# Layer 0 of a two-block model: another order for x, the weights, the tiles and the modulation steps

**Trace summary.** The page is one execution under the profiler, slowest core; times in us unless marked ns, Lnnn a source line. Parts: engine busy times, 40 slices in busy tenths (PEclk is TensorE's granted clock), DMA queues, the critical chain, the costliest instruction groups (busy, mean ns, idle before and its releaser), DMA issues.

```text
span 2972.8 us, 34281 instructions
## 1 busy us (share of the span) xinstructions
PE 2733.8 (92%) x14164; PEld 2181.2 (73%) x14164; DVE 1138.2 (38%) x1931; ACT 999.3 (34%) x1527; POOL 834.2 (28%) x359
## 2 busy tenths in 40 slices
PE   5997999999999889999999799986979999799996
PEld 4874878888888755678887676875756888588885
DVE  4785243223223446443223415414465111441323
ACT  3112233223222326443333335522344223443332
POOL 1220222222222220144343332210201444244442
PEclk9997999999999989999999899986979999899998
DMA  6323224223311210022222321121100223122221
GB/s 238 107 85 120 93 100 142 93 100 121 107 63 52 71 50 1 29 85 92 92 99 77 103 76 57 62 78 37 47 12 26 92 96 126 61 86 99 96 87 66
DMA packets 72283, 247.08 MB, mean 83 GB/s; under 512 B 8129, under 2 KB 8641, under 8 KB 72129
## 3 DMA queue, kind: packets, MB, share of 16 engines
q1 hardware_dynamic: 54464, 189.98, 18.9%
q10 hardware_dynamic: 17664, 54.92, 5.3%
HBM read 240.67 MB, written 4.19 MB: 82 GB/s over the span
## 4 chain that ended last, share of the span: by engine, by line
PE 85%; DVE 8%; ACT 4%; DMA 1%; issue 1%; DVEq 0%; ACTq 0%
PE psum L559 22%; PE psum L561 22%; PE psum L560 22%; PE psum L638 2%; PE psum L755 1%; PE psum L589 1%; PE psum L591 1%; PE psum L590 1%; PE psum L775 1%; PE psum L765 1%; PE psum L608 1%; PE psum L602 1%; ACT h_hi L1166 1%; PE psum L603 1%; DVE sq_sum L1736 1%
## 5 line engine op out<-in xcount | busy, mean ns | idle before, releaser
L2418 POOL TENSOR_TENSOR w_lo<-w_raw,w_hi 128x1024 fp32r<-128x1024 f32 (+2 forms) x355 | 834.0, 2353 | 2105.5 <-ACT w_hi L1140 2105.2
L559 PE MATMUL psum<-h_hi,w_hi 128*128 128x512 f32 (+1 forms) x2128 | 799.0, 375 | 8.1 <-DVE psum L1892 8.1
L560 PE MATMUL psum<-h_lo,w_hi 128*128 128x512 f32 (+1 forms) x2128 | 787.9, 370 | 0.0
L561 PE MATMUL psum<-h_hi,w_lo 128*128 128x512 f32 (+1 forms) x2128 | 787.8, 370 | 0.0
L1810 DVE SCALAR_TENSOR_TENSOR scratch<-psum,params,scratch 128x511 f32<-128x511 f32 (+3 forms) x416 | 277.3, 686 | 578.3 <-ACT scratch L1213 534.7
L1140 ACT CAST w_hi<-w_raw 128x1024 fp32r<-128x1024 f32 (+2 forms) x355 | 358.1, 1009 | 359.3 <-PE psum L561 275.6
L559 PEld LDWEIGHTS psum<-h_hi,w_hi 128*128 128x128 f32 x2128 | 401.7, 189 | 98.3 <-issue 12.4
L560 PEld LDWEIGHTS psum<-h_lo,w_hi 128*128 128x128 f32 x2128 | 401.6, 189 | 76.7 <-issue 1.9
L561 PEld LDWEIGHTS psum<-h_hi,w_lo 128*128 128x128 f32 x2128 | 401.2, 189 | 76.2
L559 PE MATMUL psum<-g_hi,w_hi 128*128 128x512 f32 (+1 forms) x704 | 259.4, 368 | 6.6 <-DVE g_lo L1834 6.6
L561 PE MATMUL psum<-g_hi,w_lo 128*128 128x512 f32 (+1 forms) x704 | 258.9, 368 | 0.0
(11 more groups left out here) (345 smaller groups left out, 3245.5 us busy)
## 6 DMA issues: line engine op xcount, KB each, us to landing
w_raw<-in_up SPq DMA_DIRECT2D x132, 512.0 KB, 3.2
mod_ring<-in_mod ACTq DMA_DIRECT2D x80, 512.0 KB, 4.3
w_raw<-in_down SPq DMA_DIRECT2D x48, 512.0 KB, 3.2
w_raw<-in_gate SPq DMA_DIRECT2D x24, 512.0 KB, 3.2
w_raw<-in_in_ab SPq DMA_DIRECT2D x20, 512.0 KB, 3.2
w_raw<-in_down_end SPq DMA_DIRECT2D x24, 384.0 KB, 3.0
mod_first<-in_mod SPq DMA_DIRECT2D x16, 512.0 KB, 15.2
w_raw<-in_xbc SPq DMA_DIRECT2D x16, 512.0 KB, 3.2
```

The lines of the kernel that those rows point to most:

```text
L559: T.matmul(to, hi[:, k, :], a_hi, start=k == 0, stop=False)
L560: T.matmul(to, hi[:, k, :], a_lo, start=False, stop=False)
L561: ins = T.matmul(to, lo[:, k, :], a_hi, start=False, stop=k == kt - 1)
L2418: G.tensor_tensor(w_lo[q][:, 0:size], raw[i % NRAW][:, 0:size], f32(w_hi[q][:, 0:size]), ALU.subtract).then_inc(*weight_lo.tick(i))
```

**Timings so far.**

| what | value |
|---|---|
| measured | 2978.67 us (2975.98 to 2982.54) |
| profiled execution | 2974.27 us, span 2972.8 us |
| busy: TensorE / VectorE / ScalarE / GpSimd | 92% / 38% / 34% / 28% |
| chain that ended last | TensorE 85%, VectorE 8%, ScalarE 4% |
| one tap of 128x798 on VectorE (line 1879) | 1048 ns, 120 of them |
| granted clock, 240 to 260 / 260 to 300 / 300 to 340 us | 0.63 / 0.76 / 1.00 |
| TensorE busy, 240 to 260 / 260 to 300 us | 4.97 of 20 / 32.75 of 40 us |

**Computes.**

```python
def conv_mixers(h, w_in, conv_a, conv_b, conv_b_bias, ln_g, ln_b, w_out):
    p = h @ w_in
    g_b, g_c, u_a, v_b, gate_b = jnp.split(p, [...], axis=-1)   # 512 channels each
    y_a = g_b * dwconv(g_c * u_a, conv_a)                       # 3 taps
    u = v_b * jax.nn.sigmoid(gate_b)
    u = dwconv(u, conv_b) + conv_b_bias                         # 31 taps
    y_b = jax.nn.silu(layernorm(u, ln_g, ln_b))
    return jnp.concatenate([y_a, y_b], axis=-1) @ w_out
...
h = modulate(rmsnorm(x, norm_mix), shift, scale)   # shift, scale: rows of silu(cond) @ w_mod + b_mod
```

**Patch.** x is loaded in two halves with a semaphore each. Of the 16 first modulation pieces, 8 (the scale's) are loaded next, then two weight pieces, then the other 8 (the shift's); the four of the first chunk now lie under h. The rounding of h waits for one half of the shift at a time. Gate tiles come ahead of value tiles, and long tiles ahead of short ones; u of tiles 1 to 3 is written to SBUF, and ScalarE copies it to the padded PSUM place when the convolution before is done. A table says how many taps VectorE takes before each operation. The three half products over ya, the variance and the modulation's steps are spread differently, and the first tile of the FFN and m below 3 of the output product take other numbers of steps.

```diff
-    IN_ORDER = tuple((kind, t) for t in range(4) for kind in ("long", "short"))
+    IN_ORDER = (("long", 0), ("long", 1), ("short", 0), ("long", 2), ("short", 1), ("long", 3), ("short", 2), ("short", 3))
+
+    TAPS_BEFORE = {("u", 1): 15, ("gc", 0): 16, ("side", 0): 0, ("y", 0): 4, ("lo", 0): 1,
+                   ("u", 2): 14, ("gc", 1): 14, ("side", 1): 1, ("y", 1): 5, ("lo", 1): 1,
+                   ("u", 3): 14, ("gc", 2): 14, ("side", 2): 1, ("y", 2): 5, ("lo", 2): 1,
+                   ("gc", 3): 15, ("side", 3): 1, ("y", 3): 2, ("lo", 3): 0}
...
# TensorE
-                pair_product((("in_ab", 12), ("in_ab", 16)), h, SEG_BOTH)
+                pair_product((("in_ab", 16), ("in_ab", 12)), h, SEG_BOTH)
...
-            for idx in (12 + t, 16 + t) if kind == "long" else (4 + t, 8 + t, t):
+            for idx in (16 + t, 12 + t) if kind == "long" else (4 + t, 8 + t, t):
...
-        steps(mod_work, 4)
-        mean_of_channels("ln_var", upad, lambda t: squared["ln", t])
-        steps(mod_work, 3)
-        banks.only(0, 6)
         begun = []
-        for m in range(NHALF):
+
+        def begin_out(m):
             begun.append((take(("out_ab", m), 2), *piece("out_ab", m)))
             half_product(begun[m], ya, 0, SEG_BOTH)
+
+        steps(mod_work)
+        begin_out(0)
+        steps(mod_work)
+        mean_of_channels("ln_var", upad, lambda t: squared["ln", t])
+        begin_out(1)
+        banks.only(0, 6)
+        steps(mod_work, 2)
+        begin_out(2)
+        steps(mod_work)
         for m in range(NHALF):
             half_product(begun[m], yb, 4, SEG_BOTH).then_inc(*product_done.tick(("out_ab", m)))
+            if m < 2:
+                steps(mod_work)
...
# ScalarE
-            act.wait_ge(*mod_made[layer, 2 * part + 1])
             for k in range(KD):
+                if between and k == 4:
+                    between()
+                if k % 4 == 0:
+                    act.wait_ge(*mod_made[layer, 2 * part + k // 4])
...
-        act.wait_ge(*x_in["all"])
         for k in range(KD):
+            act.wait_ge(*x_in[k // 4]["all"])
             square("mix0", k, xall[:, k, :], TALL)
...
+        def pad_u(t):
+            act.wait_ge(*gated["u", t])
+            act.wait_ge(*tapped["conv_b", t - 1])
+            for who, (t0, n, shift) in enumerate(u_cols):
+                S.copy(u_padded[:, t0 + shift:t0 + shift + n], upad[:, t, t0:t0 + n]
+                       ).then_inc(*evacuated.tick(("u", t) if who else ("u", t, 0)))
...
# VectorE
-            if t == 0:
-                dve.wait_ge(*cleared["u_padded"])
-            else:
-                dve.wait_ge(*tapped["conv_b", t - 1])
+            if t:
+                V.tensor_tensor(upad[:, t, 0:TALL], ps(("in_ab", 12 + t), 2)[:, 0:TALL], scratch[4], ALU.mult
+                                ).then_inc(*gated.tick(("u", t), bank=("in_ab", 12 + t)))
+                return
+            dve.wait_ge(*cleared["u_padded"])
...
+        taps = itertools.chain(*(long_convolution(t) for t in range(4)))
...
# the queue of loads
-        nc.sync.dma_start(xall, dram["x"].rearrange("k p t -> p k t")).then_inc(*x_in.tick("all", by=16))
+        for half in range(2):
+            tiles_of = slice(4 * half, 4 * half + 4)
+            nc.sync.dma_start(xall[:, tiles_of, :], dram["x"][tiles_of].rearrange("k p t -> p k t")
+                              ).then_inc(*x_in[half].tick("all", by=16))
...
+        modulation(0, 8)
         for i, (name, idx) in enumerate(pieces):
+            if i == 2:
+                modulation(8, MOD_FIRST)
```

More of the change, by code:

```diff
@@ L3 @@
+import itertools
 import numpy as np
@@ L230, in build @@
     MOD_FIRST = 16
-    mod_first = [place(f"mod_first{i}", SLOT, at=(arena if i < 12 else h_at - 48 * SLOT) + 4 * SLOT * i)
+    mod_first = [place(f"mod_first{i}", SLOT, at=(h_at if i < 4 else arena - 16 * SLOT) + 4 * SLOT * i)
                  for i in range(MOD_FIRST)]
@@ L357, in signal @@
         return signals[name]
-    params_in, consts_in, x_in = signal("params_in"), signal("consts_in"), signal("x_in")
+    params_in, consts_in = signal("params_in"), signal("consts_in")
+    x_in = [signal(f"x_in{i}") for i in range(2)]
     raw_in = [signal(f"raw_in{i}") for i in range(NRAW)]
@@ L595, in pair_product @@
         def pair_product(keys, acts, segs):
-            begun = [(key, take(key, 2), *piece(*key)) for key in keys]
-            for _, dst, hi, lo in begun:
+            begun = []
+            for key in keys:
+                dst, (hi, lo) = take(key, 2), piece(*key)
+                begun.append((key, dst, hi))
                 for k, (a_hi, _, made) in enumerate(acts):
@@ L603, in pair_product @@
                         T.matmul(dst[:, t0:t0 + n], lo[:, k, :], a_hi[:, t0:t0 + n], start=False, stop=False)
-            for key, dst, hi, _ in begun:
+            for key, dst, hi in begun:
                 for k, (_, a_lo, made) in enumerate(acts):
@@ L664, in ffn @@
                             product(*key, acts, segs, take(key, 2))
-                        if work:
+                        if work and i:
                             steps(work)
@@ L1129, in scalar_program, with casts @@
         n_cast = [0]
-        def casts(name, idx):
-            while n_cast[0] < min(number[name, idx] + NHALF, len(pieces)):
+        def casts(name, idx, ahead=NHALF):
+            while n_cast[0] < min(number[name, idx] + ahead, len(pieces)):
                 i = n_cast[0]
@@ L1156, in root, with round_modulated @@
                          bias=param("eps")).then_inc(*rooted.tick(what, bank=("norm", what)))
-        def round_modulated(what, layer, part, segs):
+        def round_modulated(what, layer, part, segs, between=None):
             if what != "mix0":
                 root(what, segs[-1][0] + segs[-1][1])
-            act.wait_ge(*mod_made[layer, 2 * part + 1])
             for k in range(KD):
+                if between and k == 4:
+                    between()
+                if k % 4 == 0:
+                    act.wait_ge(*mod_made[layer, 2 * part + k // 4])
                 for who, (t0, n) in enumerate(segs):
@@ L1215, in feed_forward @@
                                  ).then_inc(*centred.tick(key))
-                    if work:
+                    if work and t:
                         steps(work)
@@ L1235, in gated_sums @@
                     square(what, m, xall[:, m, 0:width], width)
-                if work and m >= NHALF:
+                if work and m != 2:
                     steps(work)
@@ L1253, in scalar_program @@
         mod_work = adaln(0)
-        steps(mod_work, 9)
-        casts("in_ab", 12)
+        steps(mod_work, 6)
+        casts(*pieces[0], 2)
         for q in (MOD_FIRST, MOD_FIRST + 1):
@@ L1258, in scalar_program @@
         steps(mod_work, 3)
-        round_modulated("mix0", 0, 0, SEG_BOTH)
+        round_modulated("mix0", 0, 0, SEG_BOTH, lambda: steps(mod_work, 3))
         def long_gate(t):
-            casts("in_ab", 12 + t)
             casts("in_ab", 16 + t)
@@ L1269, in long_gate @@
                          ).then_inc(*evacuated.tick(("gate_b", t), bank=("in_ab", 16 + t)))
+            casts("in_ab", 12 + t)
+        def pad_u(t):
[4 more added lines that the diff above has]
+                       ).then_inc(*evacuated.tick(("u", t) if who else ("u", t, 0)))
         def short_mixer(t):
@@ L1278, in short_mixer @@
             steps(mod_work)
+            if t in (1, 2):
+                pad_u(t + 1)
             casts("in_ab", 8 + t)
@@ L1284, in short_mixer @@
                          scale=param("conv_a", 4 + t)).then_inc(*centred.tick(("conv_a", t)))
+            if t == 0:
+                pad_u(1)
             steps(mod_work)
@@ L1296, in scalar_program @@
                 short_mixer(t)
+        casts("out_ab", 0)
+        steps(mod_work)
         for t in range(4):
-            steps(mod_work)
             act.wait_ge(*combined["centred", t])
             S.activation(upad[:, t, 0:CW], conv[:, t, :], ACT.Square).then_inc(*squared.tick(("ln", t)))
+        steps(mod_work)
         act.wait_ge(*mean_made["ln_var"])
@@ L1305, in scalar_program @@
                      ).then_inc(*rooted.tick("ln", bank="ln_var"))
-        steps(mod_work, 3)
-        casts("out_ab", 0)
+        steps(mod_work, 2)
         for t in range(4):
@@ L1757, in modulated_norm @@
             for k in range(KD):
+                if between and k % 4 == 0 and k:
+                    between()
                 for who, (t0, n) in enumerate(segs):
@@ L1867, in vector_program @@
         steps(mod_work, 6)
-        modulated_norm("mix0", "norm_mix", 0, 0, SEG_BOTH, factor, lambda: steps(mod_work, 6))
+        modulated_norm("mix0", "norm_mix", 0, 0, SEG_BOTH, factor, lambda: steps(mod_work, 3))
         V.memset(u_padded, 0.0).then_inc(*cleared.tick("u_padded"))
         def long_convolution(t):
+            if t:
+                dve.wait_ge(*evacuated["u", t])
```

(53 more changed lines are left out.)

**Estimate beforehand.** The prediction took TensorE to bound the whole kernel; savings of 4 (start), 7 (long tiles), 12 (taps) and 11 us (normalisation) summed to 34 us, giving 2944 us, between 2933 and 2957.

**Outcome.** The kernel now needs 1.4% less time.

The changed kernel takes 2933.3 us (2933.13 to 2936.2, 3 runs) against 2978.67 us: 0.9858 of it, with a 95% interval of 0.9843 to 0.9872. That is 45.4 us by the medians and 41.0 us by the two profiled spans (2972.8 and 2931.8 us); the profiled execution of the kernel before lies 4.4 us under its median, which is the difference.

What follows compares the result with a forecast made beforehand.

Steps and rivals of the forecast that it cites:

- The taps: End of the 31-tap convolution: long tiles earlier and a new table of taps save 12 of TensorE's 15 us wait.
- the doubt: Convolution taps: VectorE has about 44 us of work against 45 us of products per five tiles, tight, so 12 of 15.
- The long tiles' bank: Long input tiles: gate's product first and u through SBUF save 7 of the 8.1 us TensorE waits for VectorE.
- The layer norm's stretch: First mean to second half of output product: 47.5 us falls to about 35, 11 us net with modulation moved later.
- half products in the gaps: Normalisation: one half product runs before the variance, two under the square root and the reciprocal (4.95 us).
- a warm clock behind the taps: Normalisation: a warm TensorE clock shortens both means (8.36 and 7.14 us).
- Later stages: Stages behind the normalisation: they keep their time.
- The start: Before the input products: x squared by halves and h rounded without the second shift chunk; 4 us counted, not 8.
- The way to the other side: VectorE and ScalarE fall behind at every tile, TensorE stalls and drops its clock: 2990 us; chance of slower 0.02.

**Why the prediction was right, and where its sizes were off.**

**The main cause.** The kernel got faster because TensorE, which bounds it, stands still far less in the first 400 us, and so also keeps a higher granted clock: up to layer 1's first norm it is idle for 42.1 us instead of 76.1, and its matmuls take 9.5 us less. Four parts of the change make 42.7 of the 43.5 us by which it is ahead at layer 1: the bank of the long tiles (10.9 us), the taps (15.0), the stretch around the layer norm (10.8) and the first tile of the FFN (6.0). Each came back, or came alone, when that part alone was changed.

**The taps: counted 12 us, measured 15.0.** The prediction said that long tiles first and a table of taps let VectorE finish before TensorE, and took 3 us off because VectorE's work per five tiles seemed as long as TensorE's. With the tiles and taps alone put back in the old order, TensorE's wait was 15.04 us again, and 0 with the new order; the last tap ends at 225.8 us and the mean starts at 229.62. The step that failed is the doubt. In the changed kernel VectorE works 42.3 of 45.3 us for five tiles (145.6 to 190.9 us), where the prediction counted 44 of 45, and it had 3.8 us to spare at the end. The room was there before, in VectorE's own waits, which the prediction left out: 42 us from 60 to 260 us, 23.0 for TensorE and 19.2 for ScalarE's sigmoid, against 14.5 us from 60 to 226 us in the changed kernel. The two waits of the kernel before:

```profile
DVE psum L1903 <- PE psum L561: 23.0, 4, 6.9
DVE psum L1892 <- ACT scratch L1268: 19.2, 4, 10.6
```

**The long tiles' bank: counted 7 us, measured 10.9.** The prediction credited the waits alone (8.1 us) and took one off. Putting the gate's product ahead of the value's in the kernel before, and nothing else, made it 10.6 us faster at the channel mean and took the time to 0.9965 of it: the four waits went, and the granted clock between 180 and 220 us rose from 0.96 to 1.00. The mechanism was right, the term too small because what follows a wait was left out.

**The layer norm's stretch: counted 11 us, measured 10.8.** The net was right partly by luck. The prediction took 47.5 us from the mean to yb's product down to about 35, and gave 1.5 us back for two steps of modulation moved later. In fact it went down to 30.3 us, and the stretch behind it, up to the FFN's norm, grew from 64.3 to 70.8 us; there TensorE now also waits 2.4 us for the lower halves of yb. Of the two causes that the prediction named, half products in the gaps and a warm clock behind the taps, the second is small. Entering the stretch behind a wait of 15 us costs 1.4 us (102.4 us from the mean to the FFN's norm, against 101.1); with this stretch alone in the old order it took 112.4 us although no wait came before it. The order inside the stretch is what counts: with the old one TensorE's granted clock between the two means was 0.65, with the new one 1.00, and 7.5 of the 11.3 us are longer matmuls. The order has two parts that no run separates. One is the half products, which give TensorE work in the gaps. The other, which the prediction did not name, is the modulation's steps: four or three in a row in front of the variance and behind it made TensorE wait for pieces (5.4 us of waits by 420 us, the longest 3.4, against 1.5 us when they are spaced out), since a piece took 3.8 to 4.4 us from issue to landing in this stretch (medians before and after) and only two are under way.

**Later stages: counted 0, measured 6.0.** The prediction said that later stages keep their time. The first FFN tile no longer takes two steps of modulation, and a wait of the same kind stood there: TensorE stopped for 3.2 us for a piece at 397 us in the kernel before. From the FFN's norm to layer 1's first norm it took 619.8 us before, 613.8 us in the changed kernel, and 620.3 us with that alone put back. The step that failed is the one that took the FFN's part of the diff for neutral. The timeline of the kernel before has it:

```profile
397.08 0.64 PE L638 MATMUL psum<-mod_ring,cond_w 128*32 128x256 f32 x8 [3.18 <-DMA mod_ring<-in_mod]
```

**The start: counted 4 us, measured 0.8.** This term failed. x in halves did bring the first sums 4.1 us forward (18.68 for 22.75 us), as foreseen; the loads' new order gave it back. Two weight pieces of 512 KB go ahead of the shift's rows, and two more pieces of the modulation are asked for at 31.55 us on ScalarE's queue, while the DMA engines are fully busy (409 GB/s from 36 to 40 us). No run tells the two apart. TensorE then waits 2.57 us for the last chunk, its granted clock falls to 0.50 from 40 to 44 us (the lower of its two levels, 1.2 of 2.4 GHz), and the chunk takes 3.64 us for 1.93. With the loads, and ScalarE's steps with them, in the old order the first product started at 40.56 us instead of 46.40 and the kernel took 2926.0 us. With only ScalarE's copy of the last row moved ahead it started at 46.10 us. So the start could have won 6.7 us (47.24 to 40.56), and the new order of the loads and of ScalarE's steps took 5.8 of them. The prediction had seen that both shift chunks must be through TensorE first; it did not ask when the last one lands.

The Trainium skill, in "TensorE: Matmul & The Clock Gate", section "Loop structure matters more than you think", says that a loop with a long wait for a DMA between every two matmuls lets TensorE go cold and run them so. The trace shows the same behind a single wait: the chunk behind the 2.57 us wait took 3.64 us, the same chunk without a wait 1.93.

**The sum.** 4 + 7 + 12 + 11 = 34 us, against 0.8 + 10.9 + 15.0 + 10.8 + 6.0 - 2.5 = 41.0 us in the traces, and 45.4 us by the medians. The time lies at the very edge of the stated range, 0.3 us above its lower end, and that is luck: the bank, the taps and the FFN gave 12.9 us more than counted (3.9, 3.0 and 6.0), and only the start's loss (3.2 less than counted) kept the time inside. With the loads in the old order the kernel took 2926.0 us, below the range. The -2.5 us lie behind layer 1's first norm, within what that stretch differs from profile to profile (1981.4 to 1988.3 us). The way to the other side, VectorE and ScalarE falling behind at every tile, did not come: from 60 to 229 us TensorE was busy all the time at a clock of 1.00, and ScalarE's copy of u cost VectorE two waits, 2.2 us together, which did not reach TensorE.

**What to carry to other kernels.**

Before crediting an earlier load, list what lands after it and when its last byte is wanted: a transfer that moves ahead pushes back the ones it passes, and here the new order of loads and of ScalarE's steps took 5.8 of the 6.7 us that the start could have won. Where a ring of two slots feeds small steps, spread the steps a landing time apart; steps in a row made TensorE wait up to 3.4 us at a time in the norm's stretch and 3.2 us in the FFN. When a producer (the taps) ends late, look first at where it was idle earlier, and bring its input forward into that gap.

**What the runs showed of the hardware.**

An operation of 128x16 on VectorE, which reads two small SBUF tensors, took 2.09 us in the changed kernel where the kernel with the loads in the old order has 0.17 us. Timeline of the changed kernel, GpSimd and VectorE:

```profile
33.15 4.69 POOL L2455 TENSOR_TENSOR w_lo<-w_raw,w_hi 128x1024 fp32r<-128x1024 f32 x2 [32.71 <-ACT w_hi L1159]
...
33.47 2.09 DVE L1786 SCALAR_TENSOR_TENSOR gain<-mod,params 128x16 f32<-128x16 f32 x1
...
35.59 4.29 DVE L1797 SCALAR_TENSOR_TENSOR h_full<-xall,gain,psum 128x512 f32<-128x512 f32 x8
```

It starts 0.3 us after the first of GpSimd's two subtractions (2.35 us each) and ends with it, at 35.56 us. With the loads in the old order no subtraction runs beside it (33.32 us, GpSimd from 37.56). The operation behind it, whose second tensor is in PSUM, runs at 4.29 us beside the second subtraction, as it does without. The Trainium skill says this in "SBUF — State Buffer", section "SBUF: two separate sides": a VectorE operation with two SBUF inputs and a GpSimd operation that reads SBUF take one pair of ports as an exclusive lock for the whole instruction, and the other blocks. The rows agree, with 2.09 us for 0.17. So the earlier weights also held up h by some 2 us through VectorE, which the diff does not show. No run says how much of that reached the first product; by the trace it is at most 1.0 us, from the end of the last chunk's products (43.06 us) to ScalarE's copy of their row behind the first half of h (44.06 us).
